# Attention's differential map in one pass, and its bias tables prepared on GpSimd

## The edit

A differential unit no longer divides both maps by their sums. It multiplies the second by the negative lambda times the ratio of the first sum to the second, and adds the first as it is, in one pass; the result is larger than before by the first sum, z0, which the head norm takes out again, with EPS multiplied by z0 squared. The bias tables are scaled and masked by GpSimd, in two instructions each, as soon as a table has landed.

```diff
--- before.py
+++ after.py
@@ -421,6 +421,9 @@
         pick_ready = sem("pick_ready")
         pickT_out = sem("pickT_out")
         bias_used = sem("bias_used")
+        bias_ready = sem("bias_ready")
+        bias_scaled = sem("bias_scaled")
+        mask_ready = sem("mask_ready")
         bank_shared = sem("bank_shared")
         H_step = sem("H_step")
         pickT_mm = sem("pickT_mm")
@@ -1524,6 +1527,14 @@
                 for k in PAIRS:
                     pair(2 * layer + 3, k)
 
+            pool.wait_ge(mask_ready, 1)
+            for h in range(HB // 2):
+                pool.wait_ge(bias_in[h % 2], 16 * (h // 2 + 1))
+                table = btab[h % 2][:, :, :, :].rearrange("p h s k -> p (h s) k")
+                nc.gpsimd.tensor_scalar(table, table, 1.0 / QK_SCALE, None, ALU.mult).then_inc(bias_scaled, 1)
+                pool.wait_ge(bias_scaled, h + 1)
+                nc.gpsimd.tensor_tensor(table, table, mask[:, :].unsqueeze(1).to_broadcast([P, 32, GRID_W]),
+                                        ALU.add).then_inc(bias_ready, 1)
             mix_rest(0, 2 * KT)
             peer_rests(0)
             peer_rows(0)
@@ -1680,18 +1691,13 @@
             step(nc.vector.tensor_scalar(lamv[:, 5:6], lamv[:, 4:5], -LAM_INIT, None, ALU.add))
 
 
-            step(nc.vector.tensor_scalar(mask[:, :], mask[:, :], 1.0 / QK_SCALE, None, ALU.mult))
+            nc.vector.tensor_scalar(mask[:, :], mask[:, :], 1.0 / QK_SCALE, None, ALU.mult).then_inc(mask_ready, 1)
 
             def maxima(u):
                 kind, h, qt = units[u]
                 j = 2 * u
                 if kind == "near" and qt == 0:
-
-                    dve.wait_ge(bias_in[h % 2], 16 * (h // 2 + 1))
-                    table = btab[h % 2][:, :, :, :].rearrange("p h s k -> p (h s) k")
-                    step(nc.vector.scalar_tensor_tensor(out=table, in0=table, scalar=1.0 / QK_SCALE,
-                                                        in1=mask[:, :].unsqueeze(1).to_broadcast([P, 32, GRID_W]),
-                                                        op0=ALU.mult, op1=ALU.add))
+                    dve.wait_ge(bias_ready, h + 1)
                 dve.wait_ge(score_mm, u + 1)
                 if kind == "diff":
                     step(nc.vector.tensor_reduce(mx[:, j:j + 2], scores_of(u), AX, ALU.max))
@@ -1715,15 +1721,19 @@
                 kind, h, qt = units[u]
                 j = 2 * u
                 dve.wait_ge(exp_done, j + 2)
-                step(nc.vector.reciprocal(rz[:, j:j + 2], zs[:, j:j + 2]))
+                if kind == "diff":
+                    step(nc.vector.reciprocal(rz[:, j + 1:j + 2], zs[:, j + 1:j + 2]))
+                    step(nc.vector.scalar_tensor_tensor(out=nlr[:, u:u + 1], in0=rz[:, j + 1:j + 2],
+                                                        scalar=zs[:, j:j + 1], in1=lamv[:, 5:6],
+                                                        op0=ALU.mult, op1=ALU.mult))
+                else:
+                    step(nc.vector.reciprocal(rz[:, j:j + 2], zs[:, j:j + 2]))
 
                 at_least(dve, probsT_mm, turned_before(u - 1))
                 if kind == "diff":
                     to = Abuf[u % 2][:, 0:TK]
-                    step(nc.vector.tensor_tensor(nlr[:, u:u + 1], rz[:, j + 1:j + 2], lamv[:, 5:6], ALU.mult))
-                    step(nc.vector.tensor_scalar(to, Ebuf[:, (j + 1) % 4, :], nlr[:, u:u + 1], None, ALU.mult))
-                    last = nc.vector.scalar_tensor_tensor(out=to, in0=Ebuf[:, j % 4, :], scalar=rz[:, j:j + 1],
-                                                          in1=to, op0=ALU.mult, op1=ALU.add)
+                    last = nc.vector.scalar_tensor_tensor(out=to, in0=Ebuf[:, (j + 1) % 4, :], scalar=nlr[:, u:u + 1],
+                                                          in1=Ebuf[:, j % 4, :], op0=ALU.mult, op1=ALU.add)
                 else:
                     for m in range(2):
                         last = nc.vector.tensor_scalar(Abuf[u % 2][:, m * TK:(m + 1) * TK], Ebuf[:, (j + m) % 4, :],
@@ -1733,8 +1743,11 @@
             def mean_squares():
                 dve.wait_ge(osum_mm, HEAD_END)
 
-                nc.vector.tensor_scalar(oms[:, 0, :], osums, float(D // P), EPS, ALU.mult, ALU.add
-                                        ).then_inc(oms_ready, 1)
+                z0 = zs[:, 0:2 * HEAD_END:2]
+                step(nc.vector.scalar_tensor_tensor(out=oms[:, 1, :], in0=z0, scalar=EPS, in1=z0,
+                                                    op0=ALU.mult, op1=ALU.mult))
+                nc.vector.scalar_tensor_tensor(out=oms[:, 0, :], in0=osums, scalar=float(D // P), in1=oms[:, 1, :],
+                                               op0=ALU.mult, op1=ALU.add).then_inc(oms_ready, 1)
 
             def spread(h):
```

## The computation

```python
def diff_attention(q, k, v, lam, lam_init, subln_g):
    ...
        s = jnp.einsum("bhmqd,bhmkd->bhmqk", q_blk, k).astype(jnp.float32) * scale
        p = jax.nn.softmax(s, axis=-1)
        a = p[:, :, 0] - lam * p[:, :, 1]
        return jnp.einsum("bhqk,bhkd->bhqd", a.astype(v.dtype), v)
    ...
    return rms_norm(o) * subln_g * (1.0 - lam_init)

def neighbourhood_attention(q, k, v, k_ctx, v_ctx, rpb):
    ...
        s_loc = (jnp.einsum("bhqd,bhrqwd->bhqrw", q_r, k_nb).astype(jnp.float32) * scale
                 + jnp.transpose(bias, (0, 2, 1, 3)).astype(jnp.float32))
        s_ctx = jnp.einsum("bhqd,bhkd->bhqk", q_r, k_ctx).astype(jnp.float32) * scale
        s = jnp.concatenate([s_loc.reshape(b, h, GRID_W, nk), s_ctx], axis=-1)
        p = jax.nn.softmax(s, axis=-1).astype(v.dtype)
    ...

def rms_norm(x):
    xf = x.astype(jnp.float32)
    y = xf * lax.rsqrt(jnp.mean(xf * xf, axis=-1, keepdims=True) + EPS)
    return y.astype(x.dtype)
```

## The kernel as it stood

| | |
|---|---|
| time, median of 3 runs | 3528.42 us (3510.69 to 3531.58) |
| the profiled execution's own time | 3510.3 us |
| its span | 3507.3 us |
| TensorE busy | 3410.9 us (97%) |
| VectorE busy | 2316.4 us (66%) |
| ScalarE busy | 1222.3 us (35%) |
| GpSimd busy | 1260.4 us (36%) |
| attention's units, 272 to 438 us: TensorE, VectorE, ScalarE, GpSimd busy | 148.50, 133.66, 108.16, 0.00 us |

### Its profile

One profiled execution on the slowest core, in us unless ns is written; L12 is line 12 of the kernel. 1 busy time (PEld: TensorE's weight loads), 2 busy tenths in 40 slices (PEclk: granted clock), 3 DMA queues, 4 the chain that ended last, 5 costly groups with the idle time before them and its releaser, 6 DMA issues.

```text
span 3507.3 us, 47345 instructions
## 1 busy us (share of the span) xinstructions
PE 3410.9 (97%) x18224; PEld 2958.9 (84%) x18224; DVE 2316.4 (66%) x4298; ACT 1222.3 (35%) x1634; POOL 1260.4 (36%) x746
## 2 busy tenths in 40 slices
PE   7999889999999999999999989999999999999998
PEld 3886568888888888999999768888888888999998
DVE  5778720894478723988887320895377723899987
ACT  3216633333455532222222333333355532222222
POOL 0000033454200002887773453454200002888872
PEclk9999989999999999999999999999999999999999
DMA  7771030344455556999996230344455555999995
GB/s 268 259 265 49 25 144 1 117 147 145 156 198 204 209 173 218 364 351 380 369 369 226 72 110 23 109 144 144 147 210 190 222 180 202 355 356 364 358 359 200
DMA packets 286133, 735.16 MB, mean 210 GB/s; under 512 B 33363, under 2 KB 116948, under 8 KB 266197
## 3 DMA queue, kind: packets, MB, share of 16 engines
q1 hardware_dynamic: 203988, 530.63, 43.0%
q0 software_dynamic: 45056, 134.38, 10.2%
q10 hardware_dynamic: 36864, 67.13, 5.0%
HBM read 612.48 MB, written 119.54 MB: 209 GB/s over the span
## 4 chain that ended last, share of the span: by engine, by line
PE 91%; DMA 2%; DVE 2%; POOL 2%; issue 1%; ACT 1%; SPq 0%; DVEq 0%; POOLq 0%; ACTq 0%
PE ps L1378 40%; PE ps L1416 26%; PE ps L1180 5%; PE ps L1331 5%; PE ps L1282 5%; PE ps L1391 2%; PE ps L1208 1%; PE ps L1240 1%; POOL picked L1501 1%; PE ps L1220 1%; DMA act<-act_scratch 1%; PE ps L1323 1%; PE ps L1131 1%; DMA Gin<-G_scratch 1%; PE ps L1091 0%
## 5 line engine op out<-in xcount | busy, mean ns | idle before, releaser
L1378 PE MATMUL ps<-xhi,Uhi 128*128 128x512 f32 x2048 | 808.1, 395 | 0.0
L1378 PE MATMUL ps<-xhi,Ulo 128*128 128x512 f32 x2048 | 799.0, 390 | 0.0
L1378 PE MATMUL ps<-xlo,Uhi 128*128 128x512 f32 x2048 | 797.2, 389 | 0.0
L1501 POOL DMA_INDIRECT picked<-act_scratch,aidx x256 | 373.5, 1459 | 985.0 <-DMA act_scratch<-act_st 907.5
L1416 PE MATMUL ps<-Hhi,Vhi 128*128 128x384 f32 x2048 | 687.9, 336 | 15.4 <-DVE Hlo L1991 15.4
L1416 PE MATMUL ps<-Hhi,Vlo 128*128 128x384 f32 x2048 | 686.1, 335 | 0.0
L1416 PE MATMUL ps<-Hlo,Vhi 128*128 128x384 f32 x2048 | 686.0, 335 | 0.0
L1029 ACT CAST Vhi<-Vraw 128x1024 fp32r<-128x1024 f32 x256 | 269.8, 1054 | 795.4 <-PE ps L1416 767.5
L1510 POOL DMA_INDIRECT vrow<-in_V,eidx x256 | 402.8, 1574 | 153.2 <-DVE acc L2004 87.6
L988 ACT ACTIVATE act_st<-ps 128x512 f32<-128x512 f32 x256 | 153.0, 598 | 871.6 <-PE ps L1378 531.2
L1378 PEld LDWEIGHTS ps<-xhi,Ulo 128*128 128x128 f32 x2048 | 384.5, 188 | 81.6
(11 more groups left out here) (276 smaller groups left out, 4539.3 us busy)
## 6 DMA issues: line engine op xcount, KB each, us to landing
Uraw<-in_UT SPq DMA_DIRECT2D x128, 1024.0 KB, 5.7
Vraw<-in_V SPq DMA_DIRECT2D x256, 512.0 KB, 6.3
act_scratch<-act_st ACTq DMA_DIRECT2D x256, 256.0 KB, 5.5
G_scratch<-G_st SPq DMA_DIRECT2D x24, 2048.0 KB, 8.3
act<-act_scratch SPq DMA_DIRECT2D x256, 192.0 KB, 6.5
Gin<-G_scratch SPq DMA_DIRECT2D x192, 256.0 KB
modw<-in_w_mod SPq DMA_DIRECT2D x80, 512.0 KB, 4.8
ring<-in_query SPq DMA_DIRECT2D x8, 2048.0 KB, 7.7
```

The source lines that it names most:

```text
L1378: mm = nc.tensor.matmul(up_bank(m), w, x[:, k, :], start=(k == 0 and j == 0), stop=(k == KT - 1 and j == 2))
L1501: nc.gpsimd.indirect_dma_start(picked[:, :, :].rearrange("p h k -> p (h k)")[:, p:p + 1], None, act_dram[layer].rearrange("m p (t o) -> (m ...
```

## Expected

The prediction took TensorE to bound attention's differential units. Gains of 0.6, 5.8 and 4 us less 0.2 for the head norm made about 10 us, 0.3% of 3528, giving 3517 us, range 3499 to 3531.

## Timing with the edit

The kernel now needs 0.59% more time.

The kernel after takes 3546.13 us (median of 8 runs, 3529.37 to 3550.79) against 3519.57 us (8 runs, 3510.69 to 3531.58) for the kernel before on the same chip: ratio 1.0059, interval 1.0043 to 1.0075. It is slower, by about 21 us by the ratio and its interval of 15 to 26; the ratio is not the quotient of the two medians, which lie 27 us apart. The forecast was 3517 us and a little faster.

A forecast was written before the change was run, and what follows sets the result against it.

The forecast's parts named there:

- The differential units are bound by TensorE: Attention's first sixteen units: TensorE busy 10.00 of 10.00 us, so the saved VectorE pass was credited with only 0.6 us.
- The tables leave gaps of 1.96, 2.23 and 1.62 us at TensorE: Attention, after the first, third and fourth tables: TensorE stands still, 5.8 us together, credited whole as gain.
- 4 us of clock: Attention, after those gaps: granted clock falls, about 1.7 us a gap, 5 us in all, of which 4 were counted.
- GpSimd's passes take 5.1 us and stay hidden: Attention's bias tables: two GpSimd passes, about 10 us a table, landing well over 20 us before first use.
- the strongest way to the other side: Attention: GpSimd's 40 us of passes and VectorE's obstruct each other in SBUF, ending near 3535 us; no separate chance given.

## Review

### Why the prediction was wrong

**The main cause.** The change moves the scaling and masking of four bias tables to GpSimd, in two instructions of 2048 elements a partition each. Each of these instructions runs 4.5 to 5.4 us, and meanwhile VectorE's instructions on SBUF operands, even one of two numbers a partition, do not finish: they took up to 5.59 us in place of 0.2 to 1.0. VectorE makes the matrices that TensorE transposes next, so TensorE stood 9.67, 6.52 and 7.12 us, and the granted clock was 0.50 in the stretch from 280 to 290 us, against 1.00 before. GpSimd's first subtraction for the output projection, which starts near the end of attention, moved from 438.2 to 455.7 us. With the tables alone put back on VectorE the kernel took 3516.19 us, as before (ratio 0.9990, 0.9972 to 1.0009); with the tables alone on GpSimd and all else as before it was slower (1.0047, 1.0022 to 1.0071).

**That it is a hold for the length of an instruction, and no sharing of bandwidth.** With each GpSimd pass cut into eight instructions, GpSimd was busy longer in all (56.0 us against 39.7), yet VectorE's affected groups were stretched by about 5 us in sum instead of about 37 (against the kernel with the tables back: for the change, 32 divisions x 0.45 us, 16 one-pass maps x 0.22, 32 negated maxima x 0.35, 16 ratios x 0.27, and 32 reciprocals x 0.10). The stage ended 24.4 us earlier than in the change as made (first subtraction at 431.3 us against 455.7). If the two engines had shared bandwidth for as long as both run, the longer GpSimd time would not have made the loss vanish. Nor does a share of bandwidth explain 4.48 us for an instruction of two numbers a partition.

The Trainium skill states this rule. Its page "SBUF — State Buffer", section "Who interferes with whom", says that VectorE and GpSimd share a pair of SBUF ports under an exclusive lock: an instruction of VectorE in a two-port mode, or with two inputs in SBUF beside a GpSimd instruction that reads SBUF, and an instruction of GpSimd exclude each other, and "the other **fully blocks** (not throttle)". The traces agree for most holds: VectorE's ends lie at 284.45 and 289.01 us where GpSimd's lie at 284.41 and 289.00. Seven of the change's eight holds end 0.01 to 0.42 us after GpSimd's pass; the third ends 0.92 us before it, and there the measurement stands. That the negated maximum runs in a two-port mode is shown by no run. The page also exempts VectorE instructions with at most one SBUF input outside those modes; the maxima, a reduction from PSUM, kept their 1.74 us beside a running pass, which agrees.

**Step by step.**

- The differential units are bound by TensorE, and the pass that VectorE saves shows only at the start and beside the first table, with 0.6 us. Held in the sum: with the tables back on VectorE and the one-pass units kept, the first subtraction started at 437.6 us against 438.2, and the total did not change measurably. That 0.6 met 0.6 is in part luck. TensorE's wait after the first table shrank by 1.2 us, from 1.96 to 0.77, and against that the granted clock in 280 to 290 us was 0.71 where it had been 1.00. Where VectorE is held, the pass was worth more: with the tables on GpSimd, the two-pass units ended the stage 3.0 us later than the one-pass ones (458.7 against 455.7).
- The tables leave gaps of 1.96, 2.23 and 1.62 us at TensorE and lower its clock, about 10 us in all. The mechanism held and the size was off. With no engine preparing the tables the mark moved by 7 us. The gaps were counted whole, but a wait for ScalarE's copy of the transposed block had been hidden behind them, and 0.77 of the 2.23 us and 0.77 of the 1.62 stayed, so that 4.3 of the 5.8 us came back. The other 2.7 us stand where 4 us of clock and 0.4 of the rest were counted. From 340 to 440 us the granted clock did rise, from 0.93 to 0.97, while in 280 to 290 us it was 0.78 instead of 1.00; what each of these is worth was not separated.
- GpSimd's passes take 5.1 us and stay hidden, since each table lands long before its use. This is the step that failed. The length was about right (5.37 and 4.55 us), and VectorE never waited for a table. But hidden behind a deadline isn't free: the forecast looked at when GpSimd's result was wanted, and put at nothing what its passes do to VectorE in the meantime. It named that interference as the strongest way to the other side, near 3535 us, and left it out of its sum and its range; "the differential units have slack for it", it said. The slack was 0.26 us of waiting a unit before and 0.85 after the saved pass; a hold lasts 3.5 to 5.6 us.

**It could have been read before.** The trace of the kernel before has the pattern outside attention. In the expert layers GpSimd's subtraction of 1024 elements has a median of 2.40 us, and one of them takes 4.22; two VectorE instructions of the same shape stand beside it, one of 2.29 us and one of 4.36:

```profile
655.79 4.22 POOL L1495 TENSOR_TENSOR Ulo<-Uraw,Uhi 128x1024 fp32r<-128x1024 f32 x1 [1.82 <-ACT Uhi L966]
```

```profile
655.47 2.29 DVE L1849 TENSOR_TENSOR eq<-iota,rank 128x2048 f32<-128x2048 f32 x1
657.79 4.36 DVE L1853 TENSOR_TENSOR eq<-eq,topi 128x2048 f32<-128x2048 f32 x1
```

GpSimd's instruction starts 0.3 us after VectorE's first and ends at 660.01 us, 2.25 us after that one's end at 657.76, which is nearly its own usual length. VectorE's second ends at 662.15 us, 2.14 us after GpSimd's, again nearly its usual 2.29. So each seems to have stood until the other was through.

**What stays open.** At TensorE's first product with the experts' U, the change is 14.4 us behind before (635.6 against 621.2); the measured loss is about 21 us, with an interval whose lower end is 15. The two profiled executions differ by 20.1 us in span (3527.4 against 3507.3), of which 17.5 stand at the first subtraction. In the profiled runs the first expert layer's time from there to the gating MLP also differs (1307.3 us before, 1315.3 in the change), but it was 1316.1 us in the kernel with the tables back, which as a whole is as fast as before. So this difference isn't put down to the change; where the remaining few microseconds of it lie was not settled.

### What to carry to other kernels

Before work is handed to an idle GpSimd, look at what VectorE does in the same stretch: here a GpSimd instruction on SBUF held VectorE's SBUF instructions for nearly its whole length, so what counts is the length of one instruction against VectorE's slack, and not GpSimd's busy time or its deadline. If the work must run there, cut it into short instructions: here that turned a loss of 17.5 us in the stage into a gain of 6.9, though the total (ratio 0.9984, 0.9966 to 1.0002) is not clear of the kernel before. A mean or longest duration well above the median of its group, on either engine, is a hint that they already hold each other up; here the negated maximum had a median of 170 ns and a mean of 522.

### What the runs showed of the hardware

- The hold doesn't depend on how small the held instruction is: a VectorE instruction of 2 elements a partition took 4.48 us instead of 0.17.
- It works both ways. With GpSimd's passes in pieces, a scaling piece that began at 280.22 us, while VectorE's one-pass map ran until 280.76, took 1.25 us instead of 0.85. VectorE's negated maximum rose only from 169 to 213 ns in the mean.
- Short GpSimd instructions cost time of their own: a scaling of 256 elements took 0.85 us where VectorE was idle, an eighth of the 2048-element one is 0.67.
- VectorE's maxima with PSUM as the input and the table as a second operand kept their 757 ns in all kernels, also where they ran beside a GpSimd pass, from 403.83 to 405.2 us in the change.
- Some holds ended before GpSimd's shown end. The VectorE pass of 289.05 us ended at 293.53, while GpSimd's scaling is shown until 294.45; with the tables on GpSimd and the units of before, the pass of 289.34 ended at 293.61 beside a scaling shown until 294.53. With the passes in pieces, VectorE's one-pass map of 285.70 us began inside a scaling piece shown until 286.11 and still took its usual 1.02 us. GpSimd's spans are rough, and no run tells when exactly a scaling lets go.
